# Modulation product of a two-block transformer kernel: seven more of its 24 units summed on VectorE

### Which function is being tuned?

```python
for l in range(2):                        # first_block
    h = rmsnorm(x, norm_g[l])
    proj = h @ w_in[l]                    # 256 x 2048 by 2048 x 5824
    ...                                   # windowed (W), latent (M) and differential (D) attention
    x = x + concat(ya, yb, yc) @ w_out[l]
...
c_act = silu(c)                           # second_block; c is 1 x 2048
mod = c_act @ ada_w + ada_b               # 1 x 2048 by 2048 x 12288
sh1, sc1, g1, sh2, sc2, g2 = split(mod, 6)
h = rmsnorm(x, norm1_g) * (1 + sc1) + sh1
```

### Which lines change?

Seven units move from TensorE's way to VectorE's: 3, 10 and 11 in both layers, and 1 in layer 1. Units 10 and 11 get rows in `MOD_AT`. No function changes.

```diff
-BY_VECTOR = ((0, 2, 4, 5, 6), (2, 4, 5, 6))
+BY_VECTOR = ((0, 2, 3, 4, 5, 6, 10, 11), (1, 2, 3, 4, 5, 6, 10, 11))
 MOD_AT = {4: {("mla_rope", 0, 0): 4, ("mla_rope", 0, 1): 9, "end": 16}, 5: {("soft", "M0", 0): 2, ("soft", "M0", 1): 5, ("soft", "M1", 0): 9, "end": 16},
-          6: {("out", "M0", 0): 3, ("out", "M0", 1): 8, ("prep_d", 0, 0): 14, "end": 16}}
+          6: {("out", "M0", 0): 3, ("out", "M0", 1): 8, ("prep_d", 0, 0): 14, "end": 16},
+          10: {("soft", "W0", 0): 2, ("soft", "W0", 1): 4, ("soft", "W1", 0): 7, ("soft", "W1", 1): 10, ("out", "W0", 0): 13, "end": 16},
+          11: {("prep_w", 1, 0): 2, ("soft", "W2", 0): 5, ("soft", "W2", 1): 8, ("out", "W1", 0): 11, ("out", "W1", 1): 14, "end": 16}}
```

### What did one profiled run look like?

One profiled execution on the slowest core, in us unless ns is written; L12 is line 12 of the kernel. 1 busy time (PEld: TensorE's weight loads), 2 busy tenths in 40 slices (PEclk: granted clock), 3 DMA queues, 4 the chain that ended last, 5 costly groups with the idle time before them and its releaser, 6 DMA issues.

```text
span 2455.4 us, 29981 instructions
## 1 busy us (share of the span) xinstructions
PE 2311.7 (94%) x11863; PEld 1525.4 (62%) x11863; DVE 918.4 (37%) x1479; ACT 856.2 (35%) x1583; POOL 899.4 (37%) x395
## 2 busy tenths in 40 slices
PE   7999999999999998999899898999999999999997
PEld 5677777877777787778787685444444444444442
DVE  5555543125655355255533742122222222222223
ACT  5344454533455443543334732122121212121111
POOL 5566656866666586874333471000000000000000
PEclk9999999999999999999999998999999999999998
DMA  8677665686766661432223329999999999999996
GB/s 322 264 296 286 274 244 236 227 324 264 275 275 261 271 233 69 172 137 87 87 103 120 121 89 388 427 428 427 428 429 428 429 428 429 428 428 429 428 428 251
DMA packets 60805, 716.54 MB, mean 292 GB/s; under 512 B 11024, under 2 KB 11632, under 8 KB 17184
## 3 DMA queue, kind: packets, MB, share of 16 engines
q1 hardware_dynamic: 58800, 712.25, 71.1%
q10 hardware_dynamic: 1904, 2.86, 0.3%
HBM read 710.85 MB, written 4.24 MB: 291 GB/s over the span
## 4 chain that ended last, share of the span: by engine, by line
issue 39%; PE 17%; DVE 3%; ACT 2%; DMA 1%; DVEq 0%; POOLq 0%; POOL 0%; ACTq 0%
PE bank L379 5%; PE bank L389 2%; PE bank L433 2%; PE bank L443 1%; PE bank L518 1%; PE bank L524 1%; PE bank L621 1%; DMA weight_ring<-in_w_in_dram 1%; PE bank L522 1%; ACT w_hi_parts L2484 1%; DVE weight_ring L1139 0%; PE bank L481 0%; PE bank L482 0%; PE bank L479 0%; PE bank L472 0%
## 5 line engine op out<-in xcount | busy, mean ns | idle before, releaser
L2167 POOL TENSOR_TENSOR weight_ring_parts<-weight_ring,w_hi_parts 128x1024 fp32r<-128x1024 f32 (+2 forms) x368 | 871.8, 2390 | 559.9 <-ACT w_hi_parts L2484 558.8
L2484 ACT ACTIVATE w_hi_parts<-weight_ring 128x1024 fp32r<-128x1024 f32 (+2 forms) x368 | 376.9, 1043 | 435.1 <-PE bank L2254 174.8
L1504 POOL TENSOR_TENSOR rms_out<-rms_in,minus_half 128x2 f32<-128x2 f32 x2 | 1.4, 697 | 965.5 <-DVE rms_in L1850 952.4
L1587 PE MATMUL bank<-weight_ring,qk_t 128*64 128x512 f32 x1024 | 227.6, 599 | 15.3 <-DMA weight_ring<-in_expert_w_up_dram 15.3
L2243 PE MATMUL bank<-w_hi_parts,h_t_parts 128*128 128x512 f32 (+1 forms) x768 | 213.4, 401 | 2.0 <-ACT w_hi_parts L2484 2.0
L2243 PE MATMUL bank<-w_hi_parts,x_res_parts 128*128 128x512 f32 (+1 forms) x768 | 198.6, 382 | 0.0
L2254 PE MATMUL bank<-weight_ring_parts,h_t_parts 128*128 128x512 f32 (+1 forms) x768 | 193.2, 380 | 0.0
L1587 PEld LDWEIGHTS bank<-weight_ring,qk_t 128*64 128x64 f32 x1024 | 77.1, 138 | 163.0 <-issue 163.0
L2243 PEld LDWEIGHTS bank<-w_hi_parts,h_t_parts 128*128 128x128 f32 x768 | 133.1, 190 | 47.1 <-issue 17.4
L2243 PEld LDWEIGHTS bank<-w_hi_parts,x_res_parts 128*128 128x128 f32 x768 | 140.5, 189 | 29.6
L2254 PEld LDWEIGHTS bank<-weight_ring_parts,h_t_parts 128*128 128x128 f32 x768 | 139.8, 188 | 28.4
(11 more groups left out here) (471 smaller groups left out, 3597.6 us busy)
## 6 DMA issues: line engine op xcount, KB each, us to landing
weight_ring<-in_w_in_dram SPq DMA_DIRECT2D x64, 2048.0 KB, 7.7
weight_ring<-in_ada_w_dram SPq DMA_DIRECT2D x48, 2048.0 KB, 12.4
weight_ring<-in_expert_w_gate_dram SPq DMA_DIRECT2D x32, 2048.0 KB, 26.9
weight_ring<-in_expert_w_up_dram SPq DMA_DIRECT2D x32, 2048.0 KB, 18.3
weight_ring<-in_expert_w_down_dram SPq DMA_DIRECT2D x32, 2048.0 KB, 24.1
weight_ring<-in_w_out_dram SPq DMA_DIRECT2D x24, 2048.0 KB, 8.5
proj<-in_expert_w_gate_dram SPq DMA_DIRECT2D x16, 2048.0 KB, 26.7
proj<-in_expert_w_up_dram SPq DMA_DIRECT2D x16, 2048.0 KB, 15.3
```

Source lines behind the costliest of these rows:

```text
L1587: last = mm(bank[side][s, :], m.xg[:, 8 * j + k, s], weights(hu + e, 8)[:, k, :], start=j == 0 and k == 0, stop=j == 1 and k == 7)
L2167: nc.gpsimd.tensor_tensor(weights(split, True), weights(split, False), rounded(split).bitcast(f32), ALU.subtract)\
L2484: A_(rounded(split), weights(split, False), ACT.Copy).then_inc(w_hi_ready, 1)
```

### What were the times without the change?

| | |
|---|---|
| median of 3 runs | 2454.01 us (2451.16 to 2456.74) |
| span of the profiled execution | 2455.4 us |
| its own time | not given; the span stands 1.4 us above the median |
| TensorE busy | 2311.7 us, 94% |
| VectorE, ScalarE, GpSimd busy | 918.4, 856.2 and 899.4 us |
| mean granted TensorE clock | 0.982 |

### Did it help?

The kernel now needs 0.72% more time.

The changed kernel takes 2474.08 us (median of 4 runs) beside 2455.38 us for the kernel before: ratio 1.0072, 95% interval 1.006 to 1.0084. Run again beside the later experiments it was 2474.58 against 2457.91, 1.0072 again (1.0059 to 1.0085). That is 17 to 19 us slower; the forecast was 10.6 us slower, range -5 to +20.

A forecast was written before the change was run, and what follows sets the result against it. TensorE, busy 94% of the span, was taken as the bound. Terms -2.8 (unit 1), -0.4 (unit 3), 2 x 4.5 (unit 10), 2 x 0.9 (unit 11), +3 (clock) gave +10.6, 2464.6 us at the median; range 2449 to 2474.

The forecast's parts named there:

- the clock: TensorE's granted clock falls after two of six new waits near 3 us: 3 us lost, bounds 0 and 10.
- the cascade: Rival, chance 0.08: every 3 us wait drops the clock, unit 1's half lands late; +18 to +25 us, 2472 to 2479.
- Unit 3: Both layers: product ends after the rotations, TensorE waits 2.3 us; gain 0.2 us per layer, 0.4 in both.
- Unit 1: Layer 1: sum just ready for TensorE, gain 2.6 us plus 0.2 from earlier weights; 1.9 if the half lands 1 us later.
- Unit 10, the chain: Both layers: steps between softmax heads meet GpSimd; TensorE waits 1.1 and 2.9 us, unit end late; loss 4.5 us per layer.
- Unit 11: Both layers: heads, pair 5's split and last steps late, end 1.9 to 3.0 us late; net loss 0.9 us per layer.
- What came back in unit 12: TensorE's earlier 1.54 us wait for VectorE's four-instruction row goes, since one instruction now adds the row.
- Mild collisions: Rival, chance 0.27: small instructions escape GpSimd, unit 10 costs 0.6 to 2.2 us per layer, no clock falls; 2448 to 2457.
- The whole gain: Rival, chance 0.10: TensorE finds every sum ready in all seven units, 7 x 2.6 = 18 us faster, 2436.

The follow-up runs named there:

- the early units: Only unit 3 of both layers and unit 1 of layer 1 moved, against the kernel before: ratio 0.998, 5 us faster.
- The kernel with unit 10 alone: Only unit 10 moved, in both layers, steps placed as in the change, against the kernel before: ratio 1.0056, 13.8 us slower.
- the PSUM experiment: Changed kernel with row maxima of W0, W1 and W2 and their scaled copies in an idle PSUM bank: 1.004, 9.8 us slower than the kernel before.
- the placed kernel: Changed kernel with the steps of units 10 and 11 where VectorE had been idle: ratio 0.9969, 7.6 us faster than the kernel before.
- The filled kernel: Changed kernel plus three matmuls with unused results on TensorE at the ends of units 10 and 11: 1.0065, 16.0 us slower than the kernel before.
- unit 11 alone: Only unit 11 moved, in both layers, against the kernel before: ratio 1.0044, 10.8 us slower.
- a repaired unit 10: Changed kernel with only unit 10's steps moved to where VectorE was idle: ratio 1.0032, 7.9 us slower than the kernel before.
- the swap: Unit 3's product before the rotations, against the kernel before: 0.9962, 9.3 us faster, on the placed kernel; 0.9967, 8.1 us faster, with the early units only.

### Why was the prediction right, step by step?

The places, the waits and the collisions came as forecast, and without the clock the terms measured in the first profile add up to 7.2 us (-1.8 unit 1, -0.4 unit 3, +8.5 unit 10, +0.9 units 11 and 12) beside 7.6 forecast (10.6 less 3). The clock was sized at less than a third of what it took. The measured 2474.08 us so lies outside the forecast's own 2459 to 2472 and at the upper end of the whole range, inside the cascade's 2472 to 2479: the range held by its width, not by the sum.

- **Unit 3**, 0.2 us per layer with a wait of 2.3: measured 0.18 (25.53 us before, 25.35 after, from unit start to unit start) and 2.30. Right.
- **Unit 1**, 2.6 and 0.2 us: measured 1.8; the product ended 0.7 us after TensorE came, as the half landed at 530.56, 11.6 us after its issue at 518.96 and not 10.6. A landing 1 us later was to leave 1.9, so the bound was met within 0.1. Alone, the early units brought 5 us in the times (interval 2.5 to 7.4), 3.2 forecast.
- **Unit 10, the chain.** Predicted waits of 1.1 and 2.9 us and a unit end moved, together 4.5 without the clock. Measured waits are 0.80 and 2.54, heads at 4.95 us as predicted. Of the 6.9 us, the slow clock took 2.5: 1.7 between the late weighted sum and the next (6.70 us against 5.01) and 0.8 in the row sum. The remaining 4.4 are the 4.5. In layer 1 it was 6.3, 2.3 of it clock, so 4.1. The kernel with unit 10 alone agrees: in layer 1 its clock stayed at 1.00 through the 2.54 us wait, and unit 10 lasted 4.9 us longer, 0.8 of it in the row sum. Shown by the PSUM experiment (its waits gone) and by the placed kernel. Of the four heads three met GpSimd, as forecast.
- **Unit 11.** Predicted 1.9 to 3.0 us late at its end; measured 3.4, of which some 1.5 are clock (0.7 in its first pieces, 0.85 in the row sum), so 1.9. The 0.9 us wait for pair 5 stands at line 2213 as forecast. The half landed at 363.12, that is 356.0 counted from unit 11's start as forecast (356 to 357.5). What came back in unit 12 was 0.8 us after 0.6 of slow clock, so 1.4 by itself, 1.0 to 1.5 forecast. What I had not seen is that this small price held only behind a slow unit 10.
- **The clock** is the term that was mis-sized. I counted two falls of six at 1.5 us, 3 us. It fell after all six, some 4.7 us in layer 0 and 5.7 in layer 1 (in layer 1: 1.4 behind the weighted sum, 0.85 in unit 10's row sum, 1.9 in unit 11's first pieces, 1.5 in unit 12's). With 10.4 us in place of 3 the sum of 10.6 is 18, beside 17 to 19 measured. In the second profile of the same kernel it fell after five of the six and once behind unit 3's 2.33 us wait, so the count of six belongs to one execution; most of six, in place of two, belongs to the kernel. I had read the risk off short waits in unit 2: two of 0.97 us for VectorE's copies and one of 0.62 whose releaser the trace doesn't show, not three for the copies as I wrote. The fall after unit 2 of layer 1, where the kernel before had been spared and which now took 32.46 us in place of 30.86, is no part of the change: over the thirteen profiles it came 8 times there and 7 times after unit 2 of layer 0, behind the same waits.
- **Rivals.** Mild collisions: no, three of four small instructions met GpSimd's. The whole gain: no, 3.10 and 2.95 us of waiting at each end of units 10 and 11. The cascade: its first half came true, a fall after every long wait in the first profile and after all but one in the second, and so the measured time stands near its lower end; unit 1, its second half, was late by 0.7 us only. I had given it 0.08.

One point stays open. The filled kernel shows that the falls at the four ends are real, yet its time is only 1.7 us below the change's, within the intervals; in its profile a later wait took over in unit 11. So the 10.4 us are what the slow stretches lasted longer, not what the kernel would win without them. The falls inside unit 10 were not tried by themselves.

### What carries over to other kernels?

Work moved to an engine that is 37% busy is free only at the places where that engine is idle and its operands are in. Here the same seven units, 112 steps, cost 18 us or brought 8, by a table of places alone. Before a piece is put between two links of a chain, ask what stands behind the chain in the next engine's queue, and which unrelated instruction the delayed link will now meet. And when a stall is removed, look at the transfer that had been landing behind it: three times here (unit 11 alone, unit 11 behind a repaired unit 10, unit 4 behind the swap) the next limit was a half of weights that lands 10.7 to 13.2 us after its issue.

### What did the runs show of the hardware?

- A VectorE instruction on 128x2 elements took 1.0 to 2.4 us in place of 0.16 to 0.23 when a GpSimd subtraction on SBUF was under way, and, in unit 10 of the changed kernel, ended with it within 0.03 us. This held for TENSOR_SCALAR from SBUF to SBUF and for TENSOR_TENSOR with both inputs in SBUF, and no longer for TENSOR_SCALAR from PSUM. The steps of the product (one input in SBUF, one in PSUM) kept 0.78 us each beside it.
- Waits of TensorE of 2.5 to 3.1 us were followed by the 1.2 GHz level in 21 of 26 cases over the thirteen profiles (in the changed kernel six of six in one execution, five of six in another). Shorter ones were too: 6 of 19 of 2.0 to 2.4 us, among them unit 3's 2.30 us in both layers of the early units' kernel and 2.05 us at unit 10's end in layer 1 of the placed kernel, though not in its layer 0. Of 40 waits of 1.3 to 1.7 us none was.
- The same code with the same waits was followed by a fall in one execution and not in the next: behind unit 2, 15 of 26 times.
